# Decays and mask stacked on the partitions of one operand, last modulation sums in the down projection, four late tiles ahead of the first maximum

**Profiler page.** One profiled execution on the slowest core, in us unless ns is written; L12 is line 12 of the kernel. 1 busy time (PEld: TensorE's weight loads), 2 busy tenths in 40 slices (PEclk: granted clock), 3 DMA queues, 4 the chain that ended last, 5 costly groups with the idle time before them and its releaser, 6 DMA issues.

```text
span 1088.5 us, 12600 instructions; the slowest of 8 cores (1070.3 to 1088.5 us)
## 1 busy us (share of the span) xinstructions
PE 889.1 (82%) x4292; PEld 552.4 (51%) x4292; DVE 606.4 (56%) x610; ACT 372.9 (34%) x399; POOL 208.1 (19%) x213
## 2 busy tenths in 40 slices
PE   3598897489898868799999897989798898876755
PEld 0265463366666755366687555555455555521211
DVE  0223145876767662758655777877978877500003
ACT  0223121321221212223322553777577776400000
POOL 0000011122222210111000000055855444500000
PEclk9998898799999999988899897999999999999998
DMA  8999959688999998675188898899999999999993
GB/s 266 328 329 338 330 186 319 211 279 283 336 323 318 320 308 271 204 269 193 54 262 264 251 330 260 278 333 343 340 333 336 322 331 343 338 335 344 336 335 122
DMA packets 60430, 315.74 MB, mean 290 GB/s; under 512 B 7225, under 2 KB 7873, under 8 KB 36031
## 3 DMA queue, kind: packets, MB, share of 16 engines
q1 hardware_dynamic: 41935, 247.81, 68.8%
q0 software_dynamic: 18432, 67.12, 18.9%
HBM read 314.28 MB, written 0.57 MB: 289 GB/s over the span
## 4 chain that ended last, share of the span: by engine, by line
PE 43%; DMA 32%; DVE 12%; issue 5%; ACT 4%; POOL 2%; DVEq 0%; SPq 0%; POOLq 0%; ACTq 0%
PE ps L1908 15%; DMA ring<-stream 12%; DMA wada<-ada 7%; DMA dve_w<-ada 6%; DVE ring_lo L1379 4%; DMA raw<-z_w 4%; PE ps L1562 3%; DVE dve_acc L1143 3%; ACT s_hi L946 2%; DMA wv<-w_v 2%; PE ps L1536 2%; PE ps L1892 2%; PE ps L1527 2%; PE ps L1561 1%; PE ps L2012 1%
## 5 line engine op out<-in xcount | busy, mean ns | idle before, releaser
L1379 DVE TENSOR_TENSOR ring_lo<-ring,s_hi 128x2048 fp32r<-128x2048 f32 (+1 forms) x107 | 251.3, 2373 | 60.9 <-ACT s_hi L946 60.8
L946 ACT ACTIVATE s_hi<-ring 128x2048 fp32r<-128x2048 f32 (+1 forms) x107 | 197.7, 1862 | 76.4 <-PE ps L1908 61.3
L1908 PE MATMUL ps<-s_hi,x_st 128*128 128x512 f32 (+1 forms) x352 | 142.6, 411 | 32.0 <-DVE ring_lo L1379 31.8
L1908 PE MATMUL ps<-ring_lo,x_st 128*64 128x512 f32 (+1 forms) x352 | 137.4, 401 | 0.0
L1143 DVE SCALAR_TENSOR_TENSOR dve_acc<-dve_w,cT_s,dve_acc 128x1024 f32<-128x1024 f32 x90 | 115.3, 1281 | 35.3 <-DMA dve_w<-ada 30.2
L647 POOL DMA_DIRECT2D dve_w<-ada x96 | 51.3, 535 | 342.9 <-DVE dve_acc L1143 177.5
L2012 PE MATMUL ps<-ring,h_all 128*64 128x512 f32 x352 | 83.9, 600 | 38.9 <-DMA ring<-stream 37.7
L1049 DVE TENSOR_TENSOR w_lo<-raw,w_hi 128x1024 fp32r<-128x1024 f32 x22 | 26.9, 1224 | 139.5 <-ACT w_hi L730 139.3
L1908 PEld LDWEIGHTS ps<-s_hi,x_st 128*128 128x128 f32 (+1 forms) x352 | 58.4, 166 | 78.7 <-issue 51.8
L665 POOL TENSOR_TENSOR conv<-gT,vecs 128x256 f32<-128x256 f32 x11 | 24.3, 2213 | 285.3 <-ACT gT L993 285.3
L1425 DVE TENSOR_TENSOR down_sb<-ps,gate 128x512 f32<-128x512 f32 x2 | 1.4, 691 | 131.7 <-PE ps L2012 131.7
(11 more groups left out here) (278 smaller groups left out, 1583.4 us busy)
## 6 DMA issues: line engine op xcount, KB each, us to landing
ring<-stream SPq DMA_DIRECT2D x148, 1024.0 KB, 16.1
dve_w<-ada POOLq DMA_DIRECT2D x96, 512.0 KB, 9.0
wada<-ada SPq DMA_DIRECT2D x32, 1024.0 KB, 15.9
raw<-z_w SPq DMA_DIRECT2D x56, 512.0 KB, 9.3
late_w<-ada POOLq DMA_DIRECT2D x32, 512.0 KB, 5.0
wv<-w_v SPq DMA_DIRECT2D x16, 512.0 KB, 5.6
xT_s<-xT SPq DMA_DIRECT2D x4, 1536.0 KB, 18.8
xnat_s<-xnat SPq DMA_DIRECT2D x16, 384.0 KB, 7.9
```

The costliest lines, as they stand in the source:

```text
L946: nc.scalar.activation(s_hi[:, n % HI, cols], ring[SLOT_OF[n]][:, cols], ACT.Copy).then_inc(s_hi_ready, 1)
L1379: nc.vector.tensor_tensor(ring_lo[SLOT_OF[n]][:, cols], ring[SLOT_OF[n]][:, cols], s_hi[:, n % HI, cols].bitcast(F32), ALU.subtract).then_ ...
L1908: mm = nc.tensor.matmul(dst[0:rows, :], lhs, w[:, cols], start=first and p == 0, stop=last and p == len(stationary) - 1)
```

**Timings so far.**

| what | us |
|---|---|
| median of 3 runs | 1087.44 (1087.21 to 1128.4) |
| profiled execution, its own time | 1090.06 |
| span of its slowest core (core 3) | 1088.5 |
| spans of the eight cores | 1070.3 to 1088.5 |
| TensorE busy | 889.1 (82%) |
| VectorE busy | 606.4 (56%) |
| ScalarE busy | 372.9 (34%) |
| GpSimd busy | 208.1 (19%) |

**Computes.**

```python
# D_MODEL 2048, SEQ 512, CTX_LEN 256, ML_HEADS 4, D_FF 5632, N_MOD 6
def reference(x, c, ctx, c_ctx, w_ada, b_ada, w_in, ...):
    mod = (silu(c) @ w_ada + b_ada).reshape(1, 1, N_MOD, D_MODEL)      # six rows; row 5 is the last gate
    mod_c = (silu(c_ctx) @ w_ada + b_ada).reshape(1, 1, N_MOD, D_MODEL)
    y = token_mixer(modulate(x, mod, 0), modulate(ctx, mod_c, 0), ...)
    x = layer_norm(ALPHA * x + mod[..., 2, :] * y, ln1_g, ln1_b)
    f = conv_ffn(modulate(x, mod, 3), w_up, conv_w, conv_b, w_down)
    return layer_norm(ALPHA * x + mod[..., 5, :] * f, ln2_g, ln2_b)

# inside the mLSTM, for each head and each of two directions:
dmat = where(lower, bc[..., :, None] - bc[..., None, :] + ic[..., None, :], -inf)   # decays, masked
p = exp(dmat - m_t[..., None]) * einsum("bhtd,bhsd->bhts", qc, kc)
```

**Modification.** The decays' high rows, the mask and the decays' low rows now lie on the partitions of one operand: 66 rows of mask, 4 of high parts, 26 of zeros, 4 of low parts. The selecting operand has 100 rows, an identity over the mask's 66 and a one in each of the head's two rows of decays. A head's direction takes two matmuls of 256 and 512 columns, where it took eight of 256. The mask is loaded 768 wide with zero rows (96x2x768), at an earlier place in the queue. `sum_late` goes to the 17th unit of the down projection, and the addition of its bias to after the last MLP weight is split. The last head's weights are turned between the two halves of the attention's output. Four late tiles are added ahead of the first maximum of the softmax, and one fewer after each head.

```diff
-LATE_TILES, LATE_AFTER, LATE_HEADS = [2, 2, 2, 2, 2], 8, [4, 4, 4, 2]
+LATE_FIRST, LATE_TILES, LATE_AFTER, LATE_HEADS = 4, [2, 2, 2, 2, 2], 8, [3, 3, 3, 1]
...
+D_HI, D_LO = NT, 96
+D_ROWS = D_LO + 4
...
+    decay = at("decay", [D_ROWS, 2, TOK], 52)
+    decay_r = at("decay_r", [D_ROWS, 2, TOK], 52, F32R)
+    decay_top = at("decay_top", [D_ROWS, 2, TOK], 58, F32R)
+    sel_r = at("sel_r", [D_ROWS, ML_HEADS * NT], 191.6875, F32R)
... SyncE, after the last projection weight is split
+            for rows in (slice(0, D_HI), slice(D_HI + 4, D_LO)):
+                sp.dma_start(decay[rows], io["mask"][rows]).then_inc(mask_in, 16)
             sp.wait_ge(arow_sent, 16)
-            sp.dma_start(arow[:], arow_d).then_inc(mem_in, 16)
+            for r in (D_HI, D_LO):
+                sp.dma_start(decay[r:r + 4], arow_d).then_inc(mask_in, 16)
... ScalarE
-            act.wait_ge(mem_in, 48)
-            nc.scalar.activation(arow_hi[:], arow[:], ACT.Copy).then_inc(decay_hi, 1)
+            act.wait_ge(mask_in, 64)
+            nc.scalar.activation(decay_top[D_LO:], decay[D_LO:], ACT.Copy).then_inc(decay_hi, 1)
...
-            act.wait_ge(mask_in, 16)
-            nc.scalar.activation(mask_r[:], mask[:], ACT.Copy).then_inc(mask_ready, 1)
+            nc.scalar.activation(decay_r[0:D_LO], decay[0:D_LO], ACT.Copy).then_inc(mask_ready, 1)
... VectorE
+            for m in range(LATE_FIRST):
+                add_ada_late(m)
             top(0)
             top(1)
...
-            nc.vector.tensor_tensor(arow_lo[:], arow[:], arow_hi[:].bitcast(F32), ALU.subtract).then_inc(decay_lo, 1)
+            nc.vector.tensor_tensor(decay_r[D_LO:], decay[D_LO:], decay_top[D_LO:].bitcast(F32), ALU.subtract)\
+              .then_inc(decay_lo, 1)
...
             lo_weights(ML_HEADS - 1)
-            keep_mod_row5()
... behind the last s_lo_part
+            keep_mod_row5()
... TensorE
             def decays(hd, d):
                 who = sel_r[:, hd * NT:(hd + 1) * NT]
-                half = LAT // 2
-                for part in range(3):
-                    cols = slice(part * CTX, (part + 1) * CTX)
-                    dst = ps[0:NT, 6 * d + part // 2, part % 2 * CTX:(part % 2 + 1) * CTX]
-                    nc.tensor.matmul(dst, who, arow_hi[:, d, cols], start=True, stop=False)
-                    mm = nc.tensor.matmul(dst, who, arow_lo[:, d, cols], start=False, stop=(part == 0))
-                    if part:
-                        mm = nc.tensor.matmul(dst, ident_r[:], mask_r[:, d, (part - 1) * half:part * half], start=False, stop=True)
+                nc.tensor.matmul(ps[0:NT, 6 * d, CTX:], who, decay_r[:, d, 0:CTX], start=True, stop=True)
+                mm = nc.tensor.matmul(ps[0:NT, 6 * d + 1, :], who, decay_r[:, d, CTX:], start=True, stop=True)
                 mm.then_inc(a_done, 1)
...
+                if b == 0:
+                    pe.wait_ge(w_lo_kept, ML_HEADS - 1)
+                    turn_weights(ML_HEADS - 1)
-            pe.wait_ge(w_lo_kept, ML_HEADS - 1)
-            turn_weights(ML_HEADS - 1)
-
-            sum_late()
...
             def token_sums(k):
                 pe.wait_ge(xn_lo_ready, k + 1)
-                if k == 1:
-                    pe.wait_ge(row_ready, IN_STREAM + 1)
-                elif k >= 2:
+                if k >= 2:
                     pe.wait_ge(g_ready, k - 1)
...
+                if n == DOWN0 + 16:
+                    pe.wait_ge(upT_kept, CT)
+                    sum_late()
```

More of the change, by code:

```diff
@@ L159 @@
 LATE = (ADA_PARTS - IN_STREAM) * KT
-LATE_TILES, LATE_AFTER, LATE_HEADS = [2, 2, 2, 2, 2], 8, [4, 4, 4, 2]
-assert sum(LATE_TILES) + LATE_AFTER + sum(LATE_HEADS) == LATE
+LATE_FIRST, LATE_TILES, LATE_AFTER, LATE_HEADS = 4, [2, 2, 2, 2, 2], 8, [3, 3, 3, 1]
+assert LATE_FIRST + sum(LATE_TILES) + LATE_AFTER + sum(LATE_HEADS) == LATE
 DVE_ADA_ALL = [(n, x) for n in sorted(DVE_ADA) for x in DVE_ADA[n]]
@@ L237 @@
     "bias25": [4, 4, 512], "xT": [P, KT, TOK], "xnat": [KT, P, TOK], "z_w": [NU, P, 1024],
-    "kr_rot": [ROPE, 2 * LAT + ROPE], "b_gate": [ML_HEADS, 4], "sel": [ML_HEADS, ML_HEADS * NT], "pick": [P, 4, 4], "spread": [4, 2, P],
+    "kr_rot": [ROPE, 2 * LAT + ROPE], "b_gate": [ML_HEADS, 4], "sel": [D_ROWS, ML_HEADS * NT], "pick": [P, 4, 4], "spread": [4, 2, P],
     "w_uv": [P, KVK, HEADS * VD], "w_m": [P, 2, ML_HEADS, 2, P], "w_v": [KT, P, ML_INNER],
     "stream": [NW, P, D], "ln": [4, D], "fold": [P, NT + OWN],
-    "x_own": [NT, D], "xT_own": [P, KT, NT], "rot_own": [ROPE, 2, NT], "own": [P, LB, NT], "mask": [NT, 2, LAT],
+    "x_own": [NT, D], "xT_own": [P, KT, NT], "rot_own": [ROPE, 2, NT], "own": [P, LB, NT], "mask": [D_LO, 2, TOK],
     "valid": [NT, NP], "order": [NT, NT],
@@ L270, in build_program @@
     pick = at("pick_s", [P, 4, 4], 2.4375)
-    sel = at("sel_s", [ML_HEADS, ML_HEADS * NT], 2.5)
+    sel = at("sel_s", [D_ROWS, ML_HEADS * NT], 2.5)
     gbias = at("gbias", [ML_HEADS, 4], 3.5625)
@@ L310, in build_program @@
     own = at("own_s", [P, LB, NT], 193.5)
-    mask = at("mask_s", [NT, 2, LAT], 194.5625)
     dve_w = [at(f"dve_w{i}", [P, ADA], kb) for i, kb in enumerate((194.5625, 152, 156, 164, 168))]
@@ L316, in build_program @@
     mod_row = [at("mod_row0", [4, 512], 203), at("mod_row1", [4, 512], 205)]
-    mod_row5 = at("mod_row5", [4, 512], 172)
-    bias5 = at("bias5", [4, 512], 28)
+    mod_row5 = at("mod_row5", [4, 512], 148)
     gain_rows = at("gain_rows", [4, 512], 30)
@@ L575, in _ @@
             sp.dma_start(wm[:], io["w_m"]).then_inc(mem_in, 16)
-            sp.dma_start(bias5[:], io["bias25"][3]).then_inc(row_in, 16)
             for dst, row in [(gain_rows, 0), (shift_rows, 1)]:
                 sp.dma_start(dst[:], io["ln"][row].rearrange("(a m) -> a m", m=512)).then_inc(ln1_in, 16)
+            for rows in (slice(0, D_HI), slice(D_HI + 4, D_LO)):
+                sp.dma_start(decay[rows], io["mask"][rows]).then_inc(mask_in, 16)
             sp.wait_ge(arow_sent, 16)
-            sp.dma_start(arow[:], arow_d).then_inc(mem_in, 16)
+            for r in (D_HI, D_LO):
+                sp.dma_start(decay[r:r + 4], arow_d).then_inc(mask_in, 16)
             sp.dma_start(wuv[:], io["w_uv"]).then_inc(mem_in, 16)
@@ L585, in _ @@
             sp.wait_ge(dve_ada_done, IN_STREAM * KT)
-            sp.dma_start(mask[:], io["mask"]).then_inc(mask_in, 16)
             fetch_stream(3)
@@ L618, in _ @@
                 if n == JOIN - 1:
-                    sp.wait_ge(row_ready, IN_STREAM + 2)
+                    sp.wait_ge(dve_ada_done, ADA_PARTS * KT)
                     sp.dma_start(gain_r[:], io["ln"][0].partition_broadcast(NT)).then_inc(ln1_in, 16)
@@ L622, in _ @@
                 if n == GATE0 + 60:
+                    sp.dma_start(mod_row5[:], io["bias25"][3]).then_inc(row_in, 16)
                     sp.wait_ge(x1a_ready, 1)
@@ L908, in _ @@
                     x = 6 * d
-                    nc.scalar.activation(expo[:, d, :], ps[0:NT, x:x + 2, :].rearrange("p a b -> p (a b)")[:, 0:TOK],
+                    nc.scalar.activation(expo[:, d, :], ps[0:NT, x:x + 2, :].rearrange("p a b -> p (a b)")[:, CTX:],
                                          ACT.Exp, bias=tok[:, 4 * d + hd:4 * d + hd + 1]).then_inc(decay_ready, 1)
@@ L1180, in keep_mod_row5 @@
                 dve.wait_ge(row_in, 64)
-                nc.vector.tensor_tensor(mod_row5[:], ps[0:4, 2, :], bias5[:], ALU.add).then_inc(row_ready, 1)
+                nc.vector.tensor_tensor(mod_row5[:], ps[0:4, 6, :], mod_row5[:], ALU.add).then_inc(row_ready, 1)
             def fold_rows():
@@ L1265, in _ @@
             nc.vector.tensor_copy(sel_r[:], sel[:])
-            nc.vector.tensor_copy(ident_r[:], ident[0:NT, 0:NT])
             nc.vector.tensor_copy(ones_r[:], ones[:])
@@ L1297, in _ @@
                     top(i + 2)
-                for m in range(sum(LATE_TILES[:i]), sum(LATE_TILES[:i + 1])):
+                for m in range(LATE_FIRST + sum(LATE_TILES[:i]), LATE_FIRST + sum(LATE_TILES[:i + 1])):
                     add_ada_late(m)
             dve.wait_ge(decay_hi, 1)
-            nc.vector.tensor_tensor(arow_lo[:], arow[:], arow_hi[:].bitcast(F32), ALU.subtract).then_inc(decay_lo, 1)
+            nc.vector.tensor_tensor(decay_r[D_LO:], decay[D_LO:], decay_top[D_LO:].bitcast(F32), ALU.subtract)\
+              .then_inc(decay_lo, 1)
             dve.wait_ge(p_turned, len(TILES))
             nc.vector.memset(ctxT[:, KVK * ROWS:], 0.0).then_inc(ctx_kept, 1)
-            late = sum(LATE_TILES) + LATE_AFTER
-            for m in range(sum(LATE_TILES), late):
+            late = LATE_FIRST + sum(LATE_TILES) + LATE_AFTER
+            for m in range(LATE_FIRST + sum(LATE_TILES), late):
                 add_ada_late(m)
@@ L1654, in sum_late @@
                 pe.wait_ge(dve_ada_done, KT * ADA_PARTS)
-                sum_rows(2, dve_acc[0], 0, True, False)
-                sum_rows(2, dve_acc[1], 1, False, True).then_inc(dve_summed, 1)
+                sum_rows(6, dve_acc[0], 0, True, False)
```

(16 more changed lines are left out.)

**Forecast.** It took TensorE to bound the kernel between softmax and token sums, VectorE close behind, DMA not binding there. Terms 7.4 + 3.6 + 1 - 0.5 = 11.5 us took 1087.4 to 1076 us, range 1070.5 to 1082.5.

**After the run.** Run time went down by 1.1%.

The changed kernel takes 1075.58 us beside 1087.21 us, each the median of 5 runs: a ratio of 0.9889, 95% interval 0.9869 to 0.9909, or 12.1 us less (9.9 to 14.2). The ratio leaves out one run of each kernel, 1110.48 and 1128.4 us, in which the cores of one die ran slower than the others. Its profiled execution took 1071.4 us, with a span of 1069.9 us.

What follows compares the result with a forecast made beforehand.

Steps and rivals of the forecast that it cites:

- TensorE binds the heads, VectorE is close behind.: Between softmax and token sums: TensorE is the limit; VectorE waits only 0.87 us for the third head's scores.
- The decays: 1.8 us a head, 7.4 us in all, and another 1 us for fewer instructions and the covered turn of weights.: In the four heads: 1536 instead of 4096 columns save 7.4 us; fewer instructions and the covered turn may add 1 us.
- "The wait for VectorE doesn't eat this": In the heads: the decays' gain survives, as each head's VectorE work has one late tile of 1.36 us fewer.
- the fear that VectorE's chain would cost 4 us: In the heads: if VectorE's chain limits first, some 4 us of the decays' gain are lost, setting the range's upper end.
- The late sums, 3.6 us.: Between last head and token sums: 3.60 us leave the path and fall into TensorE's weight waits in the down projection.
- Four early tiles in a gap of 9.90 us: free.: Ahead of the softmax's first maximum: four tiles costing 5.4 us fit VectorE's 9.90 us gap and should cost nothing.
- the rival forecast (about 1093 us): Before the softmax: busy DMA delays the fourth early tile, and the softmax slips beyond the heads' gain; no separate chance given.
- Half a microsecond for 0.4 MB more of loads.: Larger mask and wider selector: some 0.4 MB more loads, about 1 us, at most partly on the path; 0.5 us subtracted.
- 11.5 us, 1076 us.: Whole kernel: the summed terms save 11.5 us, taking the time from 1087.4 to 1076 us.

**Why the prediction was right in its sum, and which of its terms were not.**

**Where the time came from.** The main cause is that TensorE's 64 small matmuls for decays and mask (eight a head and direction) became 16, while late tiles were taken off VectorE's work in the heads. The stretch from the first mLSTM head to the attention's output fell from 47.1 to 35.9 us. With the stacked operand alone it fell to 40.1 us, with the tiles moved and the decays left as they were it stayed at 47.2. So the stack gives 6.9 us there by itself, the tiles nothing by themselves, and 4.2 us more once the stack is in: the two engines take turns at the limit, and what relieves one shows only as far as the other lets it. Behind the heads 3.5 us more were gained, about 2 by the move of the sums and about 1.5 by a higher clock. In the softmax 0.5 us were lost.

**TensorE binds the heads, VectorE is close behind.** Right for the kernel before. After the change the order is the other way round: TensorE waits for VectorE in the third and fourth head (1.90 and 0.67 us) and 2.27 us behind them, while VectorE waits for TensorE's scores only 1.00 us behind the first head.

**The decays: 1.8 us a head, 7.4 us in all, and another 1 us for fewer instructions and the covered turn of weights.** This is the term that was mis-sized: the heads gave 11.1 us. The covered turn of weights was no gain either: 1.37 us of wait now stand before it. Two things were missed. First, time was shared out by columns: 2.94 us for 4096 gave 1.1 for 1536. The 1536 columns take 0.73 to 0.84 us at full clock, as the eight matmuls of a head and direction before weren't paid by columns alone. TensorE's timeline of the kernel before, in the third head:

```profile
505.23 0.28 PE L1794 MATMUL ps<-arow_hi,sel_r 4*66 4x256 f32 x1
505.35 0.27 PE L1795 MATMUL ps<-arow_lo,sel_r 4*66 4x256 f32 x1
505.55 0.34 PE L1797 MATMUL ps<-mask_r,ident_r 66*66 66x256 f32 x1
505.82 0.33 PE L1794 MATMUL ps<-arow_hi,sel_r 4*66 4x256 f32 x1
505.99 0.27 PE L1795 MATMUL ps<-arow_lo,sel_r 4*66 4x256 f32 x1
```

Where decays follow decays the starts are 0.12 us apart, but around the mask's matmul, where the operands go from 4 to 66 partitions and back, 0.20, 0.27 and 0.17. The weights change there too, but that alone doesn't cost it: among the token sums, matmuls of 264 columns that alternate between two weights of 128 partitions start 0.12 us apart. The Trainium skill, "TensorE: Matmul & The Clock Gate", section "Back-to-back issue gap", gives about 0.11 us from start to start for 256 columns, for matmuls without the loads of their weights. The trace agrees for the pairs of 4 partitions (0.12 us), comes near for the stacked matmuls of 100 (0.12 to 0.16 us), and shows up to 0.27 us where 4 and 66 alternate. The Trainium skill, "TensorE: Matmul & The Clock Gate", section "LDWEIGHTS (loading the stationary operand)", says that the number of partitions doesn't lengthen a weight load. The trace agrees: the loads took 0.13, 0.13 and 0.14 us for 4, 66 and 100 partitions.

Second, the granted clock. Before, it fell from 1.00 to 0.50 (from 2.4 to 1.2 GHz) at the end of the decays, in the second and fourth head within their last three matmuls, so the scores of the four heads took 9.8 us (2.27, 2.76, 2.02, 2.77); after the change they take 6.8 (1.45, 1.45, 2.44, 1.48), and the clock over the heads is 0.95 instead of 0.85. Together, from the timelines of the two slowest cores: decays 12.4 less 3.7 us, scores 9.8 less 6.8, and 2.4 us in the heads' queries and turns of weights, which had run in part at the lower clock: 14.1 us. Against that stand TensorE's waits for VectorE up to the attention's output, 4.8 us instead of 2.2. That leaves 11.5 us, and the heads of these two cores differ by 11.4.

**"The wait for VectorE doesn't eat this", because of one late tile fewer a head.** Right, and needed: with the tiles put back the heads took 40.1 us instead of 35.9. That is the size of the fear that VectorE's chain would cost 4 us, which didn't come true since the tiles went out in the same change.

**The late sums, 3.6 us.** The stretch behind the heads shrank from 9.4 to 5.9 us, 3.5 us, but not by the move of the sums alone. The size was right by luck. Between cores at the same clock level the move was worth 1.8 to 2.1 us, with the decays as before (9.4 to 7.4) and with stack and tiles (8.0 to 5.9, 9.2 to 7.4). The rest of the 3.60 us is eaten by TensorE's wait for the last head's weights from VectorE, which the sums' time used to cover and which is bare now (1.37 us). The other 1.5 us are the granted clock: the attention's output had run at 0.50 for the most part (5.4 us, 5.85 on the slowest core) and took 2.00 and 2.26 us after. With the sums moved and either the decays or the tiles as before it ran at the lower clock again, and the stretch took 7.4 us. Why the clock stood higher there with stack and tiles together isn't shown. That most of a delay in this place reaches the end is shown by the sums made four times over: there they took 12.3 us more of the stretch than in the down projection, and 11.2 us more of the whole time. That they cost nothing in the down projection is shown in the same way: 13.90 us of sums there left its length at 128.1 us.

**Four early tiles in a gap of 9.90 us: free.** Nearly. The first maximum came no later for them on any core, though by 0.16 us on the tightest, where the fourth tile's load landed late. But the cheap first tile of an accumulator (0.75 us) moved out of the softmax with them, and the fourth maximum came 0.5 us later on every core of every kernel that had the early tiles. The mechanism of the rival forecast (about 1093 us) was there, a wait of 5.12 us for that load, and was just too small.

**Half a microsecond for 0.4 MB more of loads.** No run separates it. With the stacked operand alone, which has those loads, the whole time gained 7.5 us and the stretch 6.5, so no cost is seen.

**11.5 us, 1076 us.** Measured 12.1 us (9.9 to 14.2) and 1075.58 us. That the sum is so close is luck: the stretch gave 14.5 us where the terms add up to 12, the softmax took back 0.5, and the 14.0 us that are left lie at the upper end of the interval. Nothing shows that the change gives the difference back elsewhere: of the seven kernels measured, five gained more in the whole time than in the stretch, two less. In this pair of profiles the output projection takes 101.2 us after and 98.3 before, at a clock of 0.82 and 0.89. That goes with the chip or the execution and not with a part of the change: the four kernels with parts undone, all on one chip, took 100.4 to 101.7 us there, and the two with the sums four times over, on another, 98.0 and 98.1 us, one of them with all parts of the change.

**What to carry to other kernels.**

Where two engines are within a microsecond of each other in a loop, relieve both in one change, and judge the parts together: here one part was worth 0 alone and 4.2 us beside the other. Small matmuls with operands of few partitions are priced from their starts in the timeline, not by columns, and by what the clock does behind them. A gain of 2 to 3 us is below what the whole time resolves; the length of its stretch over eight cores does it, once the cores are sorted by the clock that they were granted there, and making the disputed work four times over tells whether its place is on the path.

**What the runs showed of the hardware.**

- The granted clock fell with TensorE busy for 2.00 of 2.00 us, at the end of a head's run of small matmuls of 4 and 66 partitions, in the kernel before. The scores behind them took over 1.8 us, where the full clock gives 1.45, in every head on the slowest core of the kernel with only the tiles and sums moved; on four of the eight cores of the kernel before, the fourth head's took 1.45. With the stacked operand the first two heads' scores took 1.45 to 1.47 us on 47 of the 48 cores of six kernels, and 1.77 in the second head of the last. The Trainium skill, "TensorE: Matmul & The Clock Gate", section "What's actually happening", names the two levels and ties them to how busy TensorE has been; the trace shows the two levels, 0.50 and 1.00, but here the engine counted as busy without a gap as the clock fell. What it was in those matmuls that the fall goes with, no run separates.
- The same 32 matmuls of the attention's output took 3.78 us with the clock at 1.00 and 5.41 us where it fell to 0.50, on two cores of one execution: 1.6 us, nearly as much as the move of the sums was worth.
- 100 partitions cost little more than 4: starts 0.12 to 0.16 us apart for 256 columns, beside 0.12, and weight loads of 0.14 us beside 0.13.
- The first tile into an accumulator on VectorE, a plain product of 128x1024, took 0.75 us, and a multiply-add of the same size 1.28.
- In the down projection TensorE made up 13.90 us within twelve units, as the ring of weights went on filling meanwhile.
